# Fifteen repeated products on TensorE around the first batch's queries and turned keys, in an encoder layer on eight cores

### What is the reference?

```python
h = layer_norm(x, ln_emb_g, ln_emb_b)
proj = jnp.einsum('bsd,de->bse', h, w_in)          # q, k, v of 12 dilated and 4 differential heads
qa = partial_rope(qa...); ka = partial_rope(ka...)  # the first 32 of 128 elements of a head are rotated
s = jnp.einsum('brnqhd,brnkhd->brnhqk', qb, kn)     # scores, softmax, weighted values, rms norm per head
...
h = layer_norm(ALPHA * h + mixed @ w_out, ln1_g, ln1_b)
...                                                 # top-16 of 128 x 128 product keys in 8 heads
h = layer_norm(ALPHA * h + peer_ffn(h), ln2_g, ln2_b)  # rows of peer_u and peer_v gathered by index
```

### What was edited?

Two pieces are put into TensorE's stream; no other engine's stream is touched. Each repeats products of the form of the rotated keys' (stationary 128x128, moving 128x512, operands from `hT`, which is complete by then) and writes bank 0, whose content nobody reads: the next instruction that writes it starts it anew. Five stand between the last product of the queries and the transposes of the queries, ten between the transposes of the keys and the first product of `weights_of_queries(0)`. Ahead of the five there is a wait for the four copies of the bias out of banks 0 and 1 (`emb_b_out`).

```diff
@@ -371,6 +371,7 @@
+    IDLE_BANK, WHILE_QUERIES_LEAVE, WHILE_KEYS_TURN = 0, 5, 10
@@ -1117,8 +1118,16 @@
+            def keep_running(count):
+
+                for i in range(count):
+                    nc.tensor.matmul(bank[IDLE_BANK][:], hT[:, i, 0, 0:P],
+                                     hT[:, i, :, :].rearrange("p a s -> p (a s)"), start=True, stop=True)
+
             for tile in range(QUERY_TILES):
                 queries(0, tile)
+            pe.wait_ge(emb_b_out, 4)
+            keep_running(WHILE_QUERIES_LEAVE)
             turn_queries(0)
 
             pe.wait_ge(k_roped, 2)
@@ -1206,6 +1215,7 @@
+            keep_running(WHILE_KEYS_TURN)
             weights_of_queries(0)
             turn_rotated_queries(0)
```

### What does the profiler show before the change?

The page is one execution under the profiler, slowest core; times in us unless marked ns, Lnnn a source line. Parts: engine busy times, 40 slices in busy tenths (PEclk is TensorE's granted clock), DMA queues, the critical chain, the costliest instruction groups (busy, mean ns, idle before and its releaser), DMA issues.

```text
span 494.9 us, 5865 instructions; the slowest of 8 cores (485.1 to 494.9 us)
## 1 busy us (share of the span) xinstructions
PE 303.5 (61%) x2512; PEld 143.5 (29%) x2512; DVE 183.6 (37%) x359; ACT 64.4 (13%) x151; POOL 100.1 (20%) x76
## 2 busy tenths in 40 slices
PE   7399978998979999994657621100000366665662
PEld 2177623765349777520222300000000000000000
DVE  2679633241236322200201504999998400000002
ACT  1235113230124221300002000100000000000000
POOL 0100000000000000000000371588888633300000
PEclk9999965799999999977575755555555555555555
DMA  8999999957999399999999999999999999999990
GB/s 191 291 342 340 345 336 317 332 215 227 322 333 375 89 331 319 330 346 332 353 345 344 331 318 346 346 345 340 344 333 327 342 346 341 346 348 316 330 388 26
DMA packets 22582, 155.51 MB, mean 314 GB/s; under 512 B 2454, under 2 KB 2710, under 8 KB 3990
## 3 DMA queue, kind: packets, MB, share of 16 engines
q1 hardware_dynamic: 12896, 87.30, 52.1%
q0 software_dynamic: 9216, 67.11, 39.4%
q10 hardware_dynamic: 444, 0.72, 0.6%
HBM read 154.86 MB, written 0.26 MB: 313 GB/s over the span
## 4 chain that ended last, share of the span: by engine, by line
PE 38%; DMA 26%; issue 16%; POOL 11%; DVE 6%; ACT 1%; another core or an unknown queue 1%; SPq 0%; POOLq 0%; DVEq 0%
DMA ring<-w_query 13%; POOL rows L491 10%; DMA rows<-peer_v,pick_row 10%; PE bank L1154 6%; PE bank L1097 3%; PE bank L1260 3%; DMA h<-x 3%; PE bank L1026 3%; PE bank L1183 2%; PE bank L1032 2%; PE bank L1235 2%; PE bank L1184 2%; PE bank L1185 2%; PE bank L1078 2%; PE bank L1080 2%
## 5 line engine op out<-in xcount | busy, mean ns | idle before, releaser
L1026 PE MATMUL bank<-rows,spread_coef 128*32 128x512 f32 x256 | 60.9, 1043 | 109.3 <-DMA rows<-peer_v,pick_row 109.3
L1010 DVE CUSTOM_DVE_ANT_0 rows<-rows,x_rep 128x2048 f32<-128x2048 f32 x32 | 71.3, 2287 | 2.7 <-DMA rows<-peer_u,pick_row 2.7
L491 POOL DMA_INDIRECT rows<-peer_v,pick_row x32 | 51.0, 1592 | 33.6 <-PE bank L1026 28.7
L491 POOL DMA_INDIRECT rows<-peer_u,pick_row x32 | 45.1, 1410 | 60.7 <-DVE pick_row L985 51.2
L1026 PEld LDWEIGHTS bank<-rows,spread_coef 128*32 128x32 f32 x256 | 6.4, 138 | 163.8 <-DMA rows<-peer_v,pick_row 163.8
L922 DVE BATCH_NORM_STATS2 wide_stats<-bank 128x6 f32<-128x512 f32 x2 | 1.4, 699 | 128.9 <-PE bank L1026 128.9
L477 POOL TENSOR_TENSOR rms<-rms,mhalf 128x4 f32<-128x4 f32 x1 | 1.0, 1017 | 184.0 <-DVE rms L914 184.0
L1335 PE MATMUL bank<-ring,h1T 128*32 128x256 f32 x256 | 24.0, 531 | 16.9 <-DMA ring<-w_query 13.6
L1154 PE MATMUL bank<-ring,qT_rest 32*32 32x512 f32 x416 | 28.7, 730 | 4.6 <-DVE kT L860 1.9
L1026 PE MATMUL bank<-ring,mixT 128*32 128x512 f32 x128 | 19.1, 739 | 8.0 <-DMA ring<-w_out 8.0
L948 DVE MAX8 top_v<-key_s 128x8 f32<-128x128 f32 x4 | 1.0, 286 | 51.2 <-ACT key_s L647 51.2
(11 more groups left out here) (183 smaller groups left out, 458.2 us busy)
## 6 DMA issues: line engine op xcount, KB each, us to landing
ring<-w_q SPq DMA_DIRECT2D x16, 1024.0 KB, 28.6
ring<-w_v SPq DMA_DIRECT2D x16, 1024.0 KB, 11.1
ring<-w_out SPq DMA_DIRECT2D x16, 1024.0 KB, 14.3
ring<-w_query SPq DMA_DIRECT2D x16, 1024.0 KB, 32.2
ring<-w_k SPq DMA_DIRECT2D x12, 1024.0 KB, 13.8
ring<-w_k_rot SPq DMA_DIRECT2D x4, 1024.0 KB, 20.6
h<-x SPq DMA_DIRECT2D x4, 512.0 KB, 9.4
keysT<-keys_t SPq DMA_DIRECT2D x1, 1024.0 KB, 18.1
```

Source lines behind the costliest of these rows:

```text
L491: nc.gpsimd.indirect_dma_start(rows[g % ROW_SLOTS][:], None, peer_u if g < PICKS else peer_v, bass.IndirectOffsetOnAxis(pick_row[:, k:k + ...
L1010: nc.vector.tensor_tensor_reduce(u_rows[:], u_rows[:], x_rep[:], 1.0, 0.0, ALU.mult, ALU.add, pre[:, k:k + 1]).then_inc(dotted, 1)
L1026: ins = nc.tensor.matmul(out_bank[n * OWN:(n + 1) * OWN, :], stationary, tile[:, n * W:(n + 1) * W], start=start, stop=stop)
```

### What were the times without the change?

| | |
|---|---|
| median of three runs | 500.18 us (499.23 to 500.35) |
| the profiled execution's own time | 496.95 us |
| its span, slowest core (core 1) | 494.9 us |
| spans of the eight cores | 485.1 to 494.9 us |
| TensorE busy | 303.5 us, 61% of the span |
| VectorE, ScalarE, GpSimd busy | 183.6, 64.4, 100.1 us |
| moved by DMA | 155.51 MB, mean 314 GB/s |

### What was expected?

TensorE's start on the values, then a fixed amount of transfer, was taken to set the end. Core 1's terms summed to -9.1, core 3's to -4.9; the slowest span's -6.7 from 500.18 gave 493.5 us, range 489.5 to 499.0.

### What happened to the run time?

The kernel now needs 1.3% less time.

The changed kernel takes 494.78 us, the median of six runs (491.59 to 512.69), against 500.26 for the kernel before (499.23 to 501.27) beside it. The 512.69 is a disturbed run, which like one each of `gaps_filled` and `ten_again` counts in the median and is left out of the ratio. The ratio is 0.9874, with an interval of 0.9836 to 0.9912. That is faster by 6.3 us (4.4 to 8.2); the two medians alone lie 5.5 apart. I had forecast 493.5, a gain of 6.7.

What follows compares the result with a forecast made beforehand.

Steps and rivals of the forecast that it cites:

- TensorE before the values sets the end: Up to the values: a microsecond TensorE gains there comes out at the end nearly whole, as a fixed transfer follows.
- The five cost nothing: Behind the queries: five products, 1.15 us or 1.4 at 0.81, fit into 1.38 us of idle time, cost 0.
- The ten cost 0.4: Ahead of batch 0: ten products take 2.3 us at full clock where 1.93 were idle, +0.4.
- Key weights 4.7 us each: Batches 0 and 1: at full clock 4.7 us each instead of 7.73 and 8.21 on core 1, -3.0 and -3.5.
- The pause behind batch 0, 4.6 us: End of batch 0 to batch 1: 4.6 us at full clock instead of 6.4 on core 1, -1.8.
- rival 2: Behind batch 0: the clock falls, so batch 1 and the transposes before it cost as before; 498.8 us, chance 0.10.
- The slowest core: Whole kernel: core 3, late and with little half clock to give back, becomes slowest; slowest span 494.9 to 488.2, -6.7.
- 0.81: Clock rate core 1 had until 68.5 us, matched to a 13/16 power-limit rule; by that rule 496.2 us.
- Rival 1: From 65.8 to about 82 us: the clock stays up but at 0.81, 2.7 us less gained; 496.2 us, chance 0.08.
- Hidden or slower: Transfers after 92 us hide the gain, 500.2 us, chance 0.05; or ten products at half clock, 502.6 us, 0.07.

Runs made afterwards that it cites:

- gaps_filled: The ten products without the five, plus fills behind batch 0's key weights, among its transposes and before batch 2's scores: 493.04 us against 501.15 for the kernel before.
- ten_again: The changed kernel without the five products, run once more as the base of the third set: 492.22 us against 496.95 for the kernel before, ratio 0.9880.
- the first set: Four kernels on one chip: ten products alone, five alone, transposes as filler, twenty products ahead of batch 0; the kernel before took 496.88 us there.
- ten_only: The changed kernel without the five products behind the queries, the ten kept: 489.86 us against 496.88 for the kernel before, ratio 0.9851.
- changed_again: The changed kernel itself, five and ten products, run again on another set's chip: 493.25 us against 501.15 for the kernel before, ratio 0.9840.
- all_gaps: gaps_filled plus eight products in the two idle times behind batch 3's key weights: 487.44 us against 496.95 for the kernel before, ratio 0.9806.
- the early start: Float32 products near 14 us, before the keys; four added to the ten products alone: 493.56 us against 501.15 for the kernel before, ratio 0.9872.

### Why was the prediction right, and where its steps missed?

- **The number.** 494.78 for 493.5, well inside the range, and the ratio's 6.3 us for 6.7. Two things in it are luck. The 3.2 us between the profiled execution and the median, which I carried over from before, were 3.2 again; nothing shows that they had to be. And no core of this profile had one of the long falls that the second profile of the same kernel has on two.
- **TensorE before the values sets the end.** It held, and more nearly whole than two profiles could show: within the first set the values began 6.9 us earlier with the ten alone than with the five alone (155.9 and 162.8), and the mean span is 7.5 shorter (483.9 and 491.4).
- **The five cost nothing.** Right; the expectation beside the experiment that they might not be needed was right as well. What I had written in the prediction, that they are what keeps the clock up for the ten, was wrong: the ten alone find it up on all eight cores.
- **The ten cost 0.4.** They cost 0.1. They took 2.5 us as expected (2.3 to 2.8), but started at 65.17, right in the wake of the eight transposes, which take 1.04 us at 1.00 and had taken 1.23 at 0.81.
- **Key weights 4.7 us each.** 4.74, on every core, and 4.74 for batch 1 where the clock held. Taking the number from the 48 products in the earlier trace rows and not halving was what made it right: halving would have given 3.9.
- **The pause behind batch 0, 4.6 us.** 4.8 where the clock held, so that 1.5 us were won and not 1.8; 5.5 on cores 3, 6 and 7. The step that failed is the one on transposes and idle time. I read the cores that held the clock in batch 3's pause as a rule, and gave the fall behind batch 0, rival 2, a chance of 0.10. The sign that I had named for it, 0.50 behind batch 0, did show, on three cores with the slowest among them. It fell there on 20 of the 56 cores of the seven profiles that keep the clock up to batch 0 and leave this pause as it is. Where the pause was filled too, in four profiles, it fell there on none of the 30 cores that came to it at 1.00. As a price it was overestimated: I had batch 1 at half clock throughout. On twelve of the 20 the clock was back after 3.4 us, within batch 1 (start of batch 0 to scores 15.7 us instead of 14.2). On eight it lasted 13.7 us (one in ten_only, two in changed_again, none in the changed kernel's first profile), and then this part takes up to 18.4 us, near to rival 2 as written. So rival 2 happened in part, and the time came out right because a fall was mostly short.
- **The slowest core.** I forecast 488.2 for a core that starts late; it was 489.5 on core 7, which starts batch 0 at 67.66 as core 1 and 3 had. The 1.3 us above the forecast agree with the fall, which made the way from batch 0 to the values 91.1 us instead of 89.7; but the part behind the values differs by more than that from core to core (329.4 to 333.0), so the agreement is no proof.
- **0.81.** Before the values it was in the first profile only, on six of eight cores from 56 or 59 us on. In none of the eleven profiles of the experiments nor in that of the changed kernel does it stand between 50 and 150 us, with more load on TensorE than before. Rival 1 didn't occur; why the first execution had it stays open. The Trainium skill, TensorE: Matmul & The Clock Gate, Part 1, has a rate of 13/16 hold a whole die as long as three of its cores run dense products. The traces don't agree: in the first profile cores 2 and 3 of a die did not have it before the values while 0 and 1 did, and in all_gaps all eight cores were busy 85 of 90 us from 60 to 150 at 1.00.
- **Hidden or slower.** Neither: no DMA wait of TensorE came up in the changed kernel before the values. One does come up where the early start shortens the keys to 27.4 us, on seven cores of three profiles: for batch 0's key weights. Where it lasted 0.7 to 0.8 us (five cores) the clock held through batch 0; where it lasted 1.35 and 1.72 us it fell.

### What carries over to other kernels?

Where an engine's clock follows its activity, as TensorE's does here, a short wait can cost more than its length: about 2 us of idleness were followed by 14 to 27 us at half clock. Fill such a wait with work of no use that ends when the wait ends; what is too long is paid in full (batch 0 came 2.2 us later, the end 4.0). And fill every such wait up to the point that sets the end, since the slowest of many cores is often one on which the clock fell somewhere; filling some of them can bring a fall in one that had held.

Take the duration at the other clock from a row that was measured at it, and don't take a stretch in which the clock held for proof that it always will, above all not after a change ahead of it: look at many executions.

### What was unexpected?

- Whether the clock falls in a given pause differs from core to core and from execution to execution, by nothing that the profiles show. The same pause behind batch 0, of the same length, lost it on three of eight cores of the changed kernel's first profile for 3.4 us each; on four of the second for 3.4 or 13.7 us; on two of ten_only, one for 3.4 and one for 13.7; on one of ten_again for 13.7.
- After a fall, batch 1's products (8 of 16 places of the array) don't always bring it back, though most often it was back within them: in the ten alone core 5 ran 12.86 of 13.6 us busy at 0.50, batch 1 and the first scores:

```profile
75.00:88.60 13.60, 12.86 (x87) 5.70 (x88) 3.49 (x6) 2.25 (x4) 0.00 (x0) 0.50 1.00 315
```

- Transposes hold the clock up to batch 0 and through it on all eight cores, as products do.
- The transfers from the values to the end take 327 to 329 us on two of the chips and 331 to 333 on another, whatever the kernel, so two profiles from different chips can differ there by 2 to 6 us without a cause in the kernel.
